# Recurrent scan and output tails: slab splits moved earlier, the last two output steps taken bank by bank, the next norm's rows split in more tails

### Which function is being tuned?

```python
# block 1
h = h + concat(pool, rwkv7, diff_attention)(rmsnorm(h)) @ w_out
h = h + memory_cross_attention(rmsnorm(h), rmsnorm(mem))
h = h + conv_ffn(rmsnorm(h))
# block 2
h = h + gated(sgu, sparse_attention)(rmsnorm(h)) @ w_o
h = h + relu(rmsnorm(h) @ w_ff_in)**2 @ w_ff_out
h = rmsnorm(h)
# block 3, 528 tokens
h = h + gated(forgetting_attention, gated_delta_rule)(rms_norm(h)) @ w_out
h = h + (silu(gate) * up)(causal_conv(rms_norm(h) @ w_up)) @ w_down
out = rms_norm(h)
```

### What was edited?

Output stages: `joint` takes the last two steps bank by bank, in residual_stage, in the second group of residual_3_stage and in every down product of Ffn. The rows of the next norm are split in three more places: at the end of conv_ffn_1 (for block 2's first norm), in the output stage of block 2 and in the output stage of block 3, where the first four tiles are split during the second group. The buffers for them live across the stages, and block 2's dsa_y and sgu_u, and the cross attention's output, lie in the buffer of block 1's mixed outputs. In the scan the slab splits of ScalarE come ahead of its copies of the outputs, those of VectorE one slab further ahead, the memory norm's sums after chunk 2 in place of chunk 1, and the two banks of the memory's products change places. The diff, cut to its core:

```diff
@@ -479,7 +479,7 @@
...
             self.feed.norm.tensor(pe)
-        for j in range(self.steps):
+        for j in range(self.steps - 2 * self.joint):
             self.feed.wait(pe, self.first + j)
...
@@ -489,6 +489,16 @@
...
                     mm.then_inc(self.filled, 1)
+        if self.joint:
+            self.feed.wait(pe, self.first + self.steps - 1)
+            for b in range(self.banks):
+                for j in range(self.steps - 2, self.steps):
+                    mm = product(self.first + j, b, False, j == self.steps - 1)
+                    if b == self.banks - 1:
+                        mm.then_inc(self.feed.slabs.used, 1)
+                    elif j == self.steps - 1:
+                        mm.then_inc(self.filled, 1)
 
...
@@ -500,9 +510,15 @@
...
 
-    def __init__(self, K, ctx, gain, n, scale=None, known=False, arrived=None, src=None):
+    def __init__(self, K, ctx, gain, n, scale=None, known=False, arrived=None, src=None, like=None):
         self.K, self.n, self.arrived = K, n, arrived
         self.src = src or (lambda k: K.h[:, k, 0:n])
+        if like:
+            self.hi, self.lo, self.scale, self.tiles, self.lots = like.hi, like.lo, like.scale, like.tiles, like.lots
+            self.square, self.total, self.rstd = like.square, like.total, like.rstd
+            self.renew(gain)
+            return
         self.hi, self.lo = (K.buf(ctx, f"normed_{name}", [P, KT, n], F32R) for name in ("hi", "lo"))
...
@@ -731,21 +748,30 @@
...
             self.product(pe, i)
-        for j in range(self.downs):
-            n = self.n0 + self.ups + j
-            pe.wait_ge(slabs.lo_ready, n + 1)
+        def step(j, m, b):
+            return exact(nc, self.K.ps[:, b, :], cut(slabs.parts(self.n0 + self.ups + j), m * P, (m + 1) * P),
+                         (self.hid_hi[:, j % PARTS], self.hid_lo[:, j % PARTS]), j == 0, j == self.downs - 1)
+        for j in range(self.downs - 2):
+            pe.wait_ge(slabs.lo_ready, self.n0 + self.ups + j + 1)
             pe.wait_ge(self.hid_lo_ready, j + 1)
...
                     pe.wait_ge(self.drained, self.ups if m else self.ups - 1 if len(self.halves) == 2 else self.ups - 2)
-                mm = exact(nc, self.K.ps[:, b, :], cut(slabs.parts(n), m * P, (m + 1) * P),
-                           (self.hid_hi[:, j % PARTS], self.hid_lo[:, j % PARTS]), j == 0, j == self.downs - 1)
-                if m == KT - 1:
-                    mm.then_inc(slabs.used, 1)
-                elif j == self.downs - 1:
-                    mm.then_inc(self.filled, 1)
+                mm = step(j, m, b)
+            mm.then_inc(slabs.used, 1)
+        pe.wait_ge(slabs.lo_ready, self.n0 + self.ups + self.downs)
+        pe.wait_ge(self.hid_lo_ready, self.downs)
+        for m, b in enumerate(self.order):
+            mm, end = step(self.downs - 2, m, b), step(self.downs - 1, m, b)
+            if m == KT - 1:
+                mm.then_inc(slabs.used, 1)
+                end.then_inc(slabs.used, 1)
+            else:
+                end.then_inc(self.filled, 1)
 
...
@@ -772,14 +798,24 @@
...
 
-    def add_residual(self, dve, cols):
+    def add_residual(self, dve, cols, then=None):
         lo, hi = cols
...
                 dve.wait_ge(self.slabs.used, self.n0 + self.ups + self.downs)
-            self.nc.vector.tensor_tensor(self.K.h[:, m, lo:hi], self.K.ps[:, b, :], self.K.h[:, m, lo:hi], ALU.add)
+            self.nc.vector.tensor_tensor(self.K.h[:, m, lo:hi], self.K.ps[:, b, :], self.K.h[:, m, lo:hi], ALU.add).then_inc(self.added, 1)
+            if then and m:
+                then.split_lo(dve, m - 1)
+        if then:
+            then.split_lo(dve, KT - 1)
+    def rows_hi(self, act, then):
+        for m in range(KT):
+            act.wait_ge(self.added, m + 1)
+            then.split_hi(act, m)
+            then.take_square(act, m)
 
...
@@ -789,7 +825,7 @@
...
         feed = Feed(K, local, steps, rhs, [S])
-        group = Group(feed, KT, 0, steps, filled)
+        group = Group(feed, KT, 0, steps, filled, joint=True)
         with K.stage() as block:
...
@@ -1377,7 +1413,7 @@
...
     def bank(self, j):
-        return 6 + j % 2
+        return 7 - j % 2
 
...
@@ -1386,9 +1422,10 @@
...
                 pe.wait_ge(self.k_out, j - 1)
+            elif j == 1:
+                pe.wait_ge(rows.scaled, 1)
             else:
                 pe.wait_ge(rows.lo_ready, KT)
-                pe.wait_ge(rows.scaled, 1)
             for m in range(KT):
...
@@ -1407,6 +1444,8 @@
...
         dve.wait_ge(K.slabs.used, self.n0 + j + 1)
+        if j == 0:
+            dve.wait_ge(self.rows.scaled, 1)
         K.nc.vector.tensor_tensor(self.k[:, j, :], K.ps[:, self.bank(j), 0:MEM], self.rows.scale, ALU.mult).then_inc(self.k_out, 1)
...
@@ -1457,19 +1496,22 @@
...
                 for c in range(NCH):
+                    if c == 1:
+                        K.slabs.hi_upto(act, n0 + 2)
+                    if c == 3:
+                        rows.keep(act)
+                    if c >= 3:
+                        K.slabs.hi_upto(act, n0 + slabs_done(c) + 1)
                     act.wait_ge(y_filled, c + 1)
...
                         for k in range(KT):
+                            if rows.arrived:
+                                act.wait_ge(rows.arrived[k], 16)
+                            rows.take_square(act, k)
                             rows.split_hi(act, k)
-                            rows.take_square(act, k)
-                    if c == 1:
-                        K.slabs.hi_upto(act, n0 + 2)
+                    if c == 2:
                         rows.root(act)
-                    if c == 2:
-                        rows.keep(act)
-                    if c >= 2:
-                        K.slabs.hi_upto(act, n0 + slabs_done(c - 1) + 2)
                 K.slabs.hi_upto(act, n0 + last + 2)
...
@@ -1537,13 +1579,11 @@
...
                             rows.split_lo(dve, k)
-                        K.slabs.lo_upto(dve, n0 + 1)
-                    if c == 2:
-                        rows.invert(dve)
+                        K.slabs.lo_upto(dve, n0 + 2)
                     if 2 < c < 7:
                         memory.take_key(dve, slabs_done(c - 1) - 1)
-                    if c >= 2:
-                        K.slabs.lo_upto(dve, n0 + slabs_done(c - 1) + 1)
+                    if c > 2:
+                        K.slabs.lo_upto(dve, n0 + slabs_done(c - 1) + 2)
                     for o in range(2):
...
@@ -1555,10 +1595,14 @@
...
                     dve.wait_ge(s_ready, 4 * (c + 1))
+                    if c == 2:
+                        rows.invert(dve)
                     if 2 < c < 7:
                         memory.take_key(dve, slabs_done(c - 1))
-
-                K.slabs.lo_upto(dve, n0 + last + 1)
+                    if c > 2:
+                        K.slabs.lo_upto(dve, n0 + slabs_done(c) + 1)
+                K.slabs.lo_upto(dve, n0 + last + 2)
                 for t in range(2):
...
@@ -2144,26 +2188,27 @@
...
                 ffn.down_lo(dve)
-                ffn.add_residual(dve, (0, S))
+                ffn.add_residual(dve, (0, S), then)
 
...
             def _(pool):
-                if not ffn.rows.split:
-                    ffn.rows.add(pool)
                 for f in range(FT):
...
                     nc.gpsimd.tensor_tensor(hidden[:, f, :], hidden[:, f, :], up[:, f % 2, :], ALU.mult).then_inc(multiplied, 1)
-
-
-def block_1(K, ins):
-    with ExitStack() as span:
-        y = K.buf(span, "mix_y", [P, KT, S])
-        k, v = mixer_1(K, y, ins)
-        rows = Rows(K, span, "xa_norm_g", S)
-        residual_stage(K, lambda j: y[:, j, :], KT, rows)
-        cross_attention(K, rows, k, v, ins)
-        conv_ffn_1(K, rows)
+                then.add(pool)
+def block_1(K, y, ctx, ins):
+    k, v = mixer_1(K, y, ins)
+    rows = Rows(K, ctx, "xa_norm_g", S)
+    residual_stage(K, lambda j: y[:, j, :], KT, rows)
+    cross_attention(K, rows, y, k, v, ins)
+    conv_ffn_1(K, rows, Rows(K, ctx, "norm1_g_2", S, like=rows))
+    rows.renew(split=True)
+    return rows
 
...
@@ -2660,8 +2696,14 @@
...
         merge_stage(K, u, yb, gate, lambda m: K.xn[:, m, 0:S])
-    residual_stage(K, lambda j: K.xn[:, j, 0:S], KT)
-    ffn_2(K)
+def block_2_rest(K, ins):
+    with ExitStack() as span:
+        rows = Rows(K, span, "norm2_g_2", S)
+        residual_stage(K, lambda j: K.xn[:, j, 0:S], KT, rows)
+        rows.renew(split=True)
+        ffn_2(K, rows)
 
...
@@ -3457,7 +3499,13 @@
...
                 feed.start_hi(act)
-                feed.ahead_hi(act, range(8))
+                feed.ahead_hi(act, range(4))
+                for m in range(KT):
+                    if m in (1, 2, 3):
+                        feed.ahead_hi(act, range(3 + m, 4 + m))
+                    act.wait_ge(drained, 2 * m + 2)
+                    then.split_hi(act, m)
+                    then.take_square(act, m)
 
...
@@ -3468,14 +3516,24 @@
...
```

(57 more changed lines are left out.)

### Where does the old version spend its time?

One profiled execution on the slowest core, in us unless ns is written; L12 is line 12 of the kernel. 1 busy time (PEld: TensorE's weight loads), 2 busy tenths in 40 slices (PEclk: granted clock), 3 DMA queues, 4 the chain that ended last, 5 costly groups with the idle time before them and its releaser, 6 DMA issues. The chain is left out here.

```text
span 3141.0 us, 42465 instructions
## 1 busy us (share of the span) xinstructions
PE 2874.1 (92%) x16576; PEld 2425.6 (77%) x16576; DVE 1578.8 (50%) x2438; ACT 1044.5 (33%) x1788; POOL 576.2 (18%) x468
## 2 busy tenths in 40 slices
PE   7978878889999999998999997989898899899997
PEld 5658856668888766756788886976787799899986
DVE  4863444645554446654433336755343335566643
ACT  4353323342222322343333223445343233322222
POOL 2350101111110111341100002045354000111100
PEclk9986888889999999989999998998799599999998
DMA  4200022112222321201222221210000022222221
GB/s 139 82 14 7 28 81 87 34 62 93 94 94 94 118 74 59 90 28 54 93 90 95 98 94 56 88 41 1 6 2 1 14 89 82 80 81 88 95 94 61
DMA packets 60740, 210.63 MB, mean 67 GB/s; under 512 B 7974, under 2 KB 8614, under 8 KB 60422
## 3 DMA queue, kind: packets, MB, share of 16 engines
q1 hardware_dynamic: 60550, 207.98, 19.9%
HBM read 205.84 MB, written 2.10 MB: 66 GB/s over the span
## 5 line engine op out<-in xcount | busy, mean ns | idle before, releaser
L269 PE MATMUL ps<-normed_hi,slab_hi 128*128 128x264 f32 (+2 forms) x2568 | 878.4, 342 | 76.1 <-DVE normed_lo L534 39.1
L270 PE MATMUL ps<-normed_lo,slab_hi 128*128 128x264 f32 (+2 forms) x2568 | 860.9, 335 | 0.0
L271 PE MATMUL ps<-normed_hi,slab_lo 128*128 128x264 f32 (+2 forms) x2568 | 860.4, 335 | 0.0
L153 ACT ACTIVATE slab_hi<-ring 128x1024 fp32r<-128x1024 f32 x376 | 396.9, 1057 | 1017.5 <-PE ps L271 1000.4
L157 DVE TENSOR_TENSOR slab_lo<-ring,slab_hi 128x1024 fp32r<-128x1024 f32 x360 | 471.0, 1310 | 429.2 <-ACT slab_hi L153 428.9
L269 PEld LDWEIGHTS ps<-normed_hi,slab_hi 128*128 128x128 f32 x2568 | 494.0, 192 | 146.3 <-issue 82.0
L270 PEld LDWEIGHTS ps<-normed_lo,slab_hi 128*128 128x128 f32 x2568 | 494.5, 193 | 52.6 <-issue 4.8
L271 PEld LDWEIGHTS ps<-normed_hi,slab_lo 128*128 128x128 f32 x2568 | 492.3, 192 | 50.7
L270 PE MATMUL ps<-hidden_lo,slab_hi 128*128 128x512 f32 x608 | 238.8, 393 | 0.0
L271 PE MATMUL ps<-hidden_hi,slab_lo 128*128 128x512 f32 x608 | 238.6, 393 | 0.0
L269 PE MATMUL ps<-hidden_hi,slab_hi 128*128 128x512 f32 x608 | 236.7, 389 | 0.0
(11 more groups left out here) (535 smaller groups left out, 4013.2 us busy)
## 6 DMA issues: line engine op xcount, KB each, us to landing
ring<-in_stream SPq DMA_DIRECT2D x376, 512.0 KB, 3.3
h<-in_x SPq DMA_DIRECT2D x8, 256.0 KB, 4.9
out_features<-h SPq DMA_DIRECT2D x8, 256.0 KB, 2.1
dsa_y<-in_sgu_b SPq DMA_DIRECT2D x1, 1024.0 KB, 6.5
xn<-in_c_recip_count SPq DMA_DIRECT2D x1, 512.0 KB, 3.3
rwkv_a<-in_mem SPq DMA_DIRECT2D x1, 512.0 KB, 3.9
rwkv_b<-in_mem SPq DMA_DIRECT2D x1, 512.0 KB, 5.2
sgu_ln<-in_sgu_ln SPq DMA_DIRECT2D x1, 512.0 KB, 7.8
```

Source lines behind the costliest of these rows:

```text
L153: self.nc.scalar.activation(self.hi[:, n % PARTS, :], self.ring[:, n % SLOTS, :], ACT.Copy).then_inc(self.hi_ready, 1)
L269: nc.tensor.matmul(to, lhsT[0], rhs[0], start=start, stop=False)
L270: nc.tensor.matmul(to, lhsT[0], rhs[1], start=False, stop=False)
L271: return nc.tensor.matmul(to, lhsT[1], rhs[0], start=False, stop=stop)
```

### How long did it take before?

| | |
|---|---|
| median of 3 runs | 3129.59 us (3120.76 to 3136.58) |
| the profiled execution, and its span | 3142.38 us, 3141.0 us |
| TensorE busy | 2874.1 us, 92% |
| VectorE, ScalarE, GpSimd busy | 50%, 33%, 18% |
| mean granted TensorE clock | 0.928 |
| start to start of two matmuls of an output step, 128x512 | 0.23 us, so 0.70 us for the three of a bank |
| one bank added to h by VectorE | 0.688 us |
| one 128x512 normed_lo by VectorE | 0.747 us |
| the first addition of the first output stage | 518.9 us |

### Did it help?

Change in run time: -0.32%.

The changed kernel took 3119.99 us, the median of 20 runs, against 3135.11 us for the kernel before on the same terms: a ratio of 0.9968 (95% interval 0.9957 to 0.998), so 10.0 us less, between 6 and 13. The ratio is worked out over all runs, and the medians alone lie 15.1 us apart because the kernel before falls, but for one run, into two groups, 3121 to 3127 us and 3135 to 3139 us. The prediction said 3106 us and over 0.5% faster.

The account below looks back on a forecast made before the run. The prediction took TensorE, busy 92% of the span, as the bound. It summed 10 us (tails already split), 4 (new tails) and 9 (scan) to 23 us less, so 3106 us, 8 times in 10 between 3086 and 3124 us.

Parts of the forecast that it names:

- 14 us from the tails: Output stages' ends: 10 us from the two tails already split plus 4 us net from the new ones.
- the scan's term: Block 1's scan: earlier splits and later sums save 9 of 13 us waited for slab_lo and the norm's sums.
- the new tails' term: Three further stage ends: short waits given up against GpSimd's sum at the end, net 4 us less for all.
- Its premise that TensorE's idle time alone could be had: Whole kernel: TensorE is busy 92% of the span, so only its idle time in touched stages can be saved.
- The prediction's doubt: Scan: the recurrent chain shows through part of the gain, so 9 of the 13 us were taken.
- The two tails that were split already: Two output stages: banks complete 1.40 us apart, GpSimd's sum of squares ends about 5 us earlier; 5 us each.
- The price that the prediction had put on the new tails: New tails: each pays about 5 us for the rest of a GpSimd sum; net 4 us less for all.
- the estimate of a GpSimd rest: Each new tail: the rest of a GpSimd sum is paid at the stage's end, about 5 us.
- The prediction's strongest way to the other side: Joining brings nothing, scan stays chain-bound, new tails wait longer: about 13 us more, 3143 us; slower had chance 0.05.
- Its 7.4 us: Each new tail's wait in the slower case: the mean of three waits for a stage's end, against about 3 us.

### Why was the prediction wrong?

The main cause of the measured 10.0 us is the earlier slab split in the recurrent scan of block 1, less what the output tails cost. The scan's part of the change alone made the kernel 22 us faster (ratio 0.9929, 0.9905 to 0.9952), the slab splits alone as much (0.9924); the joined steps and new tails alone made it 24 us slower (1.0077, 1.0048 to 1.0107). The prediction had 9 us from the scan and 14 us from the tails, 23 in all: the scan's term was too small and the new tails' term had the wrong sign, because it put at nothing two places in which an engine that works in order would stand still. Its premise that TensorE's idle time alone could be had did not hold either: a third of the scan's gain is busy time.

**The scan, 9 us predicted, 24.5 us in the traces.** The prediction took most of 9.1 us of waiting for slab_lo, the remainder of a weight slab, and 4.0 us of waiting for the memory norm's sums. The mechanism was right, the size was not, for two reasons. First, the waits were read from a stretch that ended at 420 us while the scan ran to 470. The wait for slab_lo in the whole of it was 18.4 us, and fell to 2.2 us. Second, the sum had no term for the clock. The scan with the granted clock of TensorE (columns: stretch, its length, then busy time with instructions of TensorE, its weight load, VectorE, ScalarE and GpSimd, the clock, the DMA share and GB/s), in the kernel before:

```profile
363.94:470.16 106.22, 76.00 (x422) 63.79 (x423) 50.53 (x85) 24.47 (x40) 13.57 (x14) 0.82 0.20 65
```

and after:

```profile
360.02:441.73 81.71, 67.88 (x423) 57.29 (x423) 51.95 (x86) 25.82 (x40) 14.50 (x14) 0.87 0.26 84
```

TensorE's idle time fell from 30.2 to 13.8 us, the length less the busy time, so by 16.4 us. The busy time for the same matmuls fell from 76.0 to 67.9 us, so another 8.1 us came from matmuls that ran faster: in the kernel before, with short waits between the products, the clock stood at its lower level, 1.2 GHz, again and again, with 0.72 granted from 408 to 420 us and 0.78 from 420 to 432:

```profile
408.00:420.00 12.00, 9.42 (x60) 8.86 (x59) 3.27 (x8) 2.17 (x3) 0.00 (x0) 0.72 0.26 86
420.00:432.00 12.00, 6.57 (x43) 5.99 (x41) 3.93 (x8) 2.17 (x3) 0.00 (x0) 0.78 0.14 45
```

After, the same stretches are at 1.00, the full 2.4 GHz:

```profile
408.00:420.00 12.00, 11.14 (x71) 9.21 (x70) 7.18 (x15) 3.31 (x4) 0.00 (x0) 1.00 0.37 128
420.00:432.00 12.00, 12.00 (x59) 9.13 (x58) 6.87 (x11) 4.72 (x6) 0.00 (x0) 1.00 0.39 131
```

This is not a chance of one execution: in two traces without the earlier splits the scan took 106.2 us, in five with them 79.5 to 81.8, and with the splits alone moved TensorE's busy time there was 67.09 us at a clock of 0.88. The Trainium skill, page "TensorE: Matmul & The Clock Gate", section "What's actually happening", says that half rate is the default and activity releases it; the trace of the changed kernel agrees, with 0.50 in the stretch from 360 to 372 us, of which TensorE is busy 2.36 us, and 1.00 from 384 us on. The prediction's doubt, that the recurrent chain would show through, came true in a single place: a wait of 9.6 us for the state in an early chunk, where the kernel before waited 4.0 us for the sums and 1.5 for the state. By the order in time it is VectorE's queue more than the chain: VectorE splits the memory's rows and a slab from 358.32 to 367.3 us and only then writes that state.

**The two tails that were split already, 10 us predicted, about 5 us found.** Taken bank by bank, the last two steps were to let GpSimd's sum of squares end 5 us earlier against TensorE's end in each. The wait for the stage's end fell from 10.52 to 6.47 us and from 10.64 to 6.51, so 4.1 each and not 5. But the stages themselves became only 2.4 us shorter each, the first one by the run with the joined steps and new tails alone. The joined steps ask for the last slab and its rows one step early, and TensorE now waits for those where the joined steps begin: 1.5 us for rows_lo in each of the two stages, and in block 2's output stage too, where the kernel before had no such wait. In the first of them (455 to 496 us):

```profile
PE ps L269 <- DVE rows_lo L222: 1.5, 1, 1.5
```

That cost was missing from the sum, and 4.1 less 1.5 is about the 2.4 us found.

**The new tails, 4 us of gain predicted, about 22 us of loss found.** The loss is that of block 1's FFN and the touched stages behind it together, in the traces. The prediction weighed short waits that go away against 5 us of GpSimd's sum at a stage's end. What went away did so: the first stage of block 2 is 4.7 us shorter, block 3's FFN 9.8. What it did not see are two orders of work in which an engine stands still for something else.

- In an FFN the down part (its second product) splits two slabs of the next stage ahead. The second one's place is held until the last bank once two steps are joined; ScalarE waits there, VectorE behind it, and the additions to h start 1.6 us after TensorE's end. The gap at the end of block 1's FFN went from 3.58 to 16.91 us, and at the end of block 2's, which has no new split at all, from 8.21 to 13.03 us. With one slab ahead these are 6.72 and 7.31 us and the kernel takes 3105.08 us, 29 us under the one before. This one blocked prefetch hid about 15 us of the change. Without it the predicted 3106 us would have been met, but by luck: the scan gives more than its term and the new tails still lose.
- In block 3's output stage VectorE splits four tiles of the next norm ahead of the second group's slabs, while ScalarE's parts of those tiles wait for TensorE. TensorE stands for 10.51 us. With the splits put behind the slabs it is 2.56 us and the stage 9.5 us shorter.

The price that the prediction had put on the new tails was not far off. An estimate from the traces with one of the two orders put right in each: block 1's FFN and block 2's first stage together 2.3 us shorter than before, block 2's output stage and FFN 4.7 longer, block 3's output stage and FFN 5.9 shorter, so 3.5 us of gain. No run has both put right, so this sum is not shown.

The remaining new tail, block 2's output stage, shows the estimate of a GpSimd rest in its pure form: the gap went from 2.68 to 6.47 us, as in the other split tails, and the stage became 4.9 us longer (the changed kernel's first product behind it):

```profile
1516.99 0.77 PE L269 MATMUL ps<-normed_hi,slab_hi 128*128 128x512 f32 x1 [6.47 <-PEq L314]
```

It came with nothing won in the FFN behind it: with the blocked prefetch gone that FFN takes 366.61 us, against 366.86 before. Here the joined steps and the rows split in the tail are a loss by themselves. The prediction's strongest way to the other side had each new tail wait 7.4 us for its stage's end against about 3 us for its rows. That is what happened in this one place; the two large losses came from the orders of work above, which it did not have either, and it missed the time because it set the scan and the joined steps at no gain. Its 7.4 us was a mean over three waits, of which one, 1.0 us, was no such tail; the two that were stood at 10.5 and 10.6 us.

### What carries over to other kernels?

When two steps are joined so that their buffers come free together, look for every split or load ahead that waits for one of those buffers: an engine that takes its work in order stops there, and all that was to overlap stands behind it. Before moving work for the next stage into this one, put each in-order queue's waits beside what the busiest engine needs next. And read a stage's waits over the whole stage, with the granted clock beside them: short waits in a row cost their own length and slower matmuls between them.

### What did the hardware show that was not expected?

Block 3's recurrent part, with the same instructions in the kernel before, the changed one and the one with the scan's part alone, took 73.87, 64.38 and 59.18 us, at granted clocks of 0.55, 0.66 and 0.77. In the seven traces it took about 73.9 us three times, 64.4 twice and 59.2 twice. One of the 73.9 is the kernel that differs from the changed one only in a later stage, block 3's output stage, so it is not the change that sets it; what does is not shown. In the kernel before and with the scan's part alone:

```profile
2429.88:2503.75 73.87, 64.55 (x321) 53.21 (x321) 19.86 (x46) 11.52 (x28) 0.00 (x0) 0.55 0.00 1
```

```profile
2398.66:2457.84 59.18, 49.85 (x320) 41.71 (x321) 19.88 (x46) 11.51 (x28) 0.00 (x0) 0.77 0.00 1
```

VectorE's and ScalarE's busy times are equal to 0.03 us and TensorE's idle time is 9.3 us in each; TensorE's rate differs. In a stretch of many small dependent matmuls the clock alone moves the time by 15 us, more than the whole change did, so a comparison of two single traces is to be made stage by stage.

In the tail of block 1's FFN in the changed kernel GpSimd's first addition began at 1040.39 us. VectorE's normed_lo that began before it took 0.74 us, the next ones beside GpSimd's additions 1.16 and 1.25 us. The first two of them, with the addition to h between:

```profile
1039.96 0.74 DVE L550 SCALAR_TENSOR_TENSOR normed_lo<-h,vecs,normed_hi 128x512 fp32r<-128x512 f32 x1
1040.62 0.68 DVE L808 TENSOR_TENSOR h<-ps,h 128x512 f32<-128x512 f32 x1
1041.22 1.16 DVE L550 SCALAR_TENSOR_TENSOR normed_lo<-h,vecs,normed_hi 128x512 fp32r<-128x512 f32 x1
```

The addition to h, which reads one operand from PSUM, keeps its 0.68 us. The Trainium skill's page "GPSIMD Engine Reference", section "1. Specifications", says that the two engines share their SBUF interfaces and that VectorE's instructions with two SBUF inputs contend; this trace agrees, 0.74 against 1.16 us.
